# Entry into the experts: residual beside the last attention product, router by tokens, modulation on two engines

### What does this kernel compute?

```python
        # 384 tokens (128 context, 256 latent), D = 1024
        xp = xp + mp[2] * op                    # gated residual of the attention
        xs = xs + ms[2] * os_
        hp = modulate(rms_norm(xp, norm2_g[i]), mp[3], mp[4])
        hs = modulate(rms_norm(xs, norm2_g[i]), ms[3], ms[4])
...
def moe_swiglu(h, w_router, w1, w3, w2):
    b, s, d = h.shape
    t = h.reshape(b * s, d)
    logits = (t @ w_router).astype(F32)
    top_v, top_i = lax.top_k(logits, TOP_K)
    top_w = jax.nn.softmax(top_v, axis=-1)
    gates = jnp.sum(jax.nn.one_hot(top_i, N_EXPERTS, dtype=F32) * top_w[..., None], axis=-2).astype(t.dtype)
    out = jnp.zeros_like(t)
    for e in range(N_EXPERTS):
        out = out + gates[:, e:e + 1] * swiglu(t, w1[e], w3[e], w2[e])
    return out.reshape(b, s, d)
```

### What was edited?

In the last pair, gate and residual of the first seven pairs' sum are applied while the last product still runs, and each chunk of the last product is gated and added as it ends. The low split of weight chunk MOE + 1 moves from the last pair to behind the modulation. The normalised rows are turned into eight PSUM banks; ScalarE modulates the even blocks and VectorE the odd ones. The router takes the tokens as the stationary side and gives logits by token, block by block between the transposes, so that the turning back falls away. VectorE copies one of the three token chunks to `xn`, and the exponential's use moves behind the routing.

```diff
--- before.py
+++ after.py
...
@@ -290,7 +290,7 @@
             return sem(name), NORMS.index(q) * per + value
 
 
-        def norm_act(act, q, layer, n, before_, count, banks=(6, 7) * 4, between=None):
+        def norm_act(act, q, layer, n, before_, count, banks=(6, 7) * 4, between=None, blocks=range(DK)):
             for c in range(TC):
                 act.wait_ge(sem(before_), max(count, c + 1))
                 act.activation(xn[:, c, :], x[:, c, :], ACT.Square, scale=D ** -0.5,
@@ -302,7 +302,7 @@
             if layer == n == 0:
                 make_hi(act, PW1)
             act.wait_ge(sem("mods"), 8 * layer + 4 * n + 4)
-            for j in range(DK):
+            for j in blocks:
                 act.wait_ge(*of_norm(q, "turned", DK, j + 1))
                 for cond, a, b in ((1, 0, P), (0, P, T)):
                     act.activation(hf[:, j, a:b], ps[:, banks[j], a:b], ACT.Identity,
@@ -327,6 +327,7 @@
                 last.then_inc(sem("turned"), 1)
 
         MLA_BANKS = (6, 7, 0, 1) * 2
+        MOE_BANKS = (5, 6, 7, 0, 1, 2, 3, 4)
         CONV_BANKS = (2, 3, 6, 7, 0, 1, 6, 7)
         ADA_BANKS = ((5, 4), (6, 6), (7, 7), (2, 2), (6, 7), (0, 1))
         FFN_BANKS = (2, 3, 4, 5) * 2
@@ -811,12 +812,14 @@
             attend(NPAIR - 1, 1, more=False)
 
 
-            norm_act(act, "moe", 1, 1, "mla_x", 0)
-            act.wait_ge(sem("tok_turned"), 1)
-            for c in range(TC):
-                act.activation(xn[:, c, :].rearrange("p (k b a) -> p b a k", k=DK, b=DK),
-                               ps[:, 2 * c:2 * c + 2, :].rearrange("p u (b a k) -> p (u b) a k", b=DK // 2, k=DK), ACT.Copy)\
-                    .then_inc(sem("tok_made"), 1)
+            norm_act(act, "moe", 1, 1, "mla_x", 0, MOE_BANKS, blocks=range(0, DK, 2))
+            def token_views(c):
+                return (xn[:, c, :].rearrange("p (k b a) -> p b a k", k=DK, b=DK),
+                        ps[:, 2 * c:2 * c + 2, :].rearrange("p u (b a k) -> p (u b) a k", b=DK // 2, k=DK))
+
+            for c in (0, 2):
+                act.wait_ge(sem("tok_turned"), c + 1)
+                act.activation(*token_views(c), ACT.Copy).then_inc(sem("tok_made"), 1)
             act.wait_ge(sem("gap_made"), 1)
             act.activation(rt[:, 9, :, 1:2], rt[:, 9, :, 0:1], ACT.Exp).then_inc(sem("gap_exp"), 1)
 
@@ -1183,26 +1186,55 @@
                             o, e = ((0, P), (P, 4 * P), (4 * P, 7 * P))[c]
                             dve.tensor_scalar(pr[:, h, o:e], pr[:, h, o:e], st[:, 3 * h + c:3 * h + c + 1], None,
                                               ALU.mult).then_inc(sem("p_made"), 1)
+                def gated(c):
+                    return gate[:, 1 if c == 0 else 0, :]
+
+                def earlier(c, part):
+
+                    if part == 0:
+                        step(dve.tensor_tensor(yacc[:, c, :], yacc[:, c, :], gated(c), ALU.mult))
+                    else:
+                        step(dve.tensor_tensor(x[:, c, :], x[:, c, :], yacc[:, c, :], ALU.add))
+
                 if more:
                     make_lo(dve, out_chunk, L(3))
                     keys(n + 1, L)
+                else:
+                    dve.wait_ge(sem("att_y"), TC * n + 1)
+                    dve.wait_ge(sem("gate_in"), 96)
+                    earlier(0, 0)
                 for h in range(2):
                     dve.wait_ge(sem("p_turned"), at(2 * n + h + 1, L(2)))
                     dve.tensor_copy(pT[:, h, 512:7 * P], ps[:, 5 + 2 * h, 0:T]).then_inc(sem("pT_lo"), 1)
-                make_lo(dve, out_chunk + 1 if more else MOE + 1, L(3))
+                if more:
+                    make_lo(dve, out_chunk + 1, L(3))
+                else:
+                    earlier(1, 0)
+                    earlier(1, 1)
                 for h in range(2):
                     dve.wait_ge(sem("oT_hi"), at(2 * n + h + 1, L(2)))
                     dve.tensor_tensor(oTl[:, h, :], ps[:, 3 + h, 0:T], oTh[:, h, :], ALU.subtract).then_inc(sem("oT_lo"), 1)
                 if more:
                     query_sums(n + 1, L)
                     query_rotation(n + 1, L)
-                add_out(0)
-                if more:
+                    add_out(0)
                     query_scale(n + 1, L)
-                add_out(1)
-                if more:
+                    add_out(1)
                     make_lo(dve, out_chunk + 2, L(3))
-                add_out(2)
+                    add_out(2)
+                else:
+                    earlier(0, 1)
+                    earlier(2, 0)
+                    earlier(2, 1)
+                    for c in range(TC):
+                        if c < 2:
+                            dve.wait_ge(sem("out_made"), 2 * n + c + 1)
+                        else:
+                            dve.wait_ge(chunk_used, MOE)
+                        dve.tensor_tensor(yacc[:, c, :], ps[:, 2 * c:2 * c + 2, :].rearrange("p a b -> p (a b)"), gated(c),
+                                          ALU.mult).then_inc(sem("att_y"), 1)
+                        dve.wait_ge(sem("att_y"), TC * n + c + 2)
+                        dve.tensor_tensor(x[:, c, :], x[:, c, :], yacc[:, c, :], ALU.add).then_inc(sem("mla_x"), 1)
 
             keys(0, turns())
             dve.wait_ge(sem("tq_in"), 4 * 16)
@@ -1221,16 +1253,18 @@
                 step.end(NPAIR // 2 - 1)
             attend(NPAIR - 2)
             attend(NPAIR - 1, more=False)
-            dve.wait_ge(sem("att_y"), TC * NPAIR + 1)
-            dve.wait_ge(sem("gate_in"), 96)
-            residual(dve, step, "mla", lambda c: yacc[:, c, :])
+            dve.wait_ge(sem("mla_x"), TC)
 
 
             norm_dve(dve, step, "moe")
+            dve.wait_ge(sem("mods"), 16)
+            for j in range(1, DK, 2):
+                dve.wait_ge(*of_norm("moe", "turned", DK, j + 1))
+                for cond, a, b in ((1, 0, P), (0, P, T)):
+                    dve.tensor_scalar(hf[:, j, a:b], ps[:, MOE_BANKS[j], a:b], modA[:, 1, 1, cond, j:j + 1],
+                                      modv[:, 1, cond, 2, j:j + 1], ALU.mult, ALU.add).then_inc(sem("moe_modulated_odd"), 1)
+            make_lo(dve, MOE + 1)
             dve.wait_ge(sem("moe_const"), 6)
-            dve.wait_ge(sem("logit_rows"), 1)
-            dve.tensor_copy(lgT[:, :], ps[0:NE, 5, 0:T]).then_inc(sem("logit_copied"), 1)
-            dve.wait_ge(sem("logits_made"), 1)
             L, W, O1, O2, L2, GT, M, TMP = (rt[:, i, :, :] for i in range(8))
             stt = rt[:, 8, :, :]
             gap = rt[:, 9, :, :]
@@ -1240,9 +1274,11 @@
             def one(t, i):
                 return t[:, :, i:i + 1].to_broadcast(wide)
 
-            step(dve.tensor_copy(L, ps[:, 6, 0:TC * NE].rearrange("p (c e) -> p c e", c=TC)))
             for c in range(TC):
                 step(dve.tensor_scalar(rev[:, c, :], iota[:, 0:NE], -1.0, float(NE), ALU.mult, ALU.add))
+            dve.wait_ge(sem("logits_made"), 1)
+            dve.tensor_copy(L, ps[:, 5:8, 0:NE]).then_inc(sem("logits_read"), 1)
+            dve.wait_ge(sem("logits_read"), 1)
 
             def best(src, oh, m):
 
@@ -1257,10 +1293,9 @@
             best(L2, O2, 2)
             step(dve.tensor_tensor(M, O1, O2, ALU.add))
             dve.tensor_tensor(gap[:, :, 0:1], stt[:, :, 2:3], stt[:, :, 0:1], ALU.subtract).then_inc(sem("gap_made"), 1)
-            dve.wait_ge(sem("gap_exp"), 1)
-            step(dve.tensor_scalar(gap[:, :, 2:3], gap[:, :, 1:2], 1.0, None, ALU.add))
-            step(dve.reciprocal(gap[:, :, 3:4], gap[:, :, 2:3]))
-
+            dve.wait_ge(sem("tok_turned"), 2)
+            dve.tensor_copy(xn[:, 1, :].rearrange("p (k b a) -> p b a k", k=DK, b=DK),
+                            ps[:, 2:4, :].rearrange("p u (b a k) -> p (u b) a k", b=DK // 2, k=DK)).then_inc(sem("tok_made"), 1)
             dve.wait_ge(sem("ranked"), 1)
             rk = ps[:, 7, 0:TC * NE].rearrange("p (c e) -> p c e", c=TC)
             step(dve.scalar_tensor_tensor(out=R[:, :, :], in0=rk[:, :, 0:1], scalar=BIG, in1=M[:, :, 0:1], op0=ALU.add, op1=ALU.mult))
@@ -1291,6 +1326,9 @@
                 step(dve.tensor_tensor(TMP, W, chosen, ALU.mult))
                 step(dve.tensor_reduce(rowf[:, :, i:i + 1], TMP, AX, ALU.add))
             dve.tensor_copy(rows_of[:, :, :], rowf[:, :, :]).then_inc(sem("rows_made"), 1)
+            dve.wait_ge(sem("gap_exp"), 1)
+            step(dve.tensor_scalar(gap[:, :, 2:3], gap[:, :, 1:2], 1.0, None, ALU.add))
+            step(dve.reciprocal(gap[:, :, 3:4], gap[:, :, 2:3]))
 
             has, to, w = xj[:, 0, :, :], xj[:, 1, :, :], xj[:, 2, :, :]
             over = [P, NX, NE]
@@ -1733,22 +1771,28 @@
             attend(NPAIR - 1, 1, more=False)
 
 
-            norm_pe(pe, "moe")
+            def modulated(k):
+
+                pe.wait_ge(sem("moe_modulated_odd" if k % 2 else "moe_modulated"), 2 * (k // 2 + 1))
+
             pe.wait_ge(sem("att_y"), TC * NPAIR + 1)
+            norm_pe(pe, "moe", MOE_BANKS, range(4))
```

(24 more changed lines are left out.)

### What does the profiler show before the change?

The page is one execution under the profiler, slowest core; times in us unless marked ns, Lnnn a source line. Parts: engine busy times, 40 slices in busy tenths (PEclk is TensorE's granted clock), DMA queues, the critical chain, the costliest instruction groups (busy, mean ns, idle before and its releaser), DMA issues.

```text
span 1518.0 us, 18585 instructions
## 1 busy us (share of the span) xinstructions
PE 1380.8 (91%) x6639; PEld 1107.7 (73%) x6639; DVE 1054.2 (69%) x1351; ACT 750.3 (49%) x753; POOL 60.3 (4%) x97
## 2 busy tenths in 40 slices
PE   4999959999999979799999948899999999999983
PEld 1885436899999967687777735688787878878762
DVE  1586995433333366788888753878888888888864
ACT  2420253231313144556555524667777777777751
POOL 2000000400000001000000011000000000000001
PEclk8999989999999989799999977999999999999996
DMA  9888265994343323221222312989999999999963
GB/s 357 297 335 320 79 241 209 371 363 138 111 138 111 104 68 109 74 80 63 76 76 83 111 57 99 351 298 373 356 396 372 368 366 395 374 355 395 373 231 139
DMA packets 91161, 349.54 MB, mean 230 GB/s; under 512 B 6911, under 2 KB 43079, under 8 KB 61927
## 3 DMA queue, kind: packets, MB, share of 16 engines
q1 hardware_dynamic: 80672, 315.38, 56.2%
q0 software_dynamic: 8144, 26.52, 4.8%
q10 hardware_dynamic: 2295, 6.98, 1.2%
HBM read 324.01 MB, written 24.84 MB: 230 GB/s over the span
## 4 chain that ended last, share of the span: by engine, by line
PE 77%; DVE 12%; ACT 5%; issue 3%; DMA 1%; DVEq 0%; ACTq 0%; POOL 0%; POOLq 0%
PE ps L267 22%; PE ps L269 22%; PE ps L268 22%; DVE v L937 3%; DVE wl L251 2%; PE ps L1666 2%; ACT wh L245 2%; DVE hm L1321 2%; PE ps L1392 2%; PE ps L1697 1%; PE ps L1438 1%; PE ps L1670 1%; PE ps L326 1%; PE ps L1806 1%; DVE x L353 1%
## 5 line engine op out<-in xcount | busy, mean ns | idle before, releaser
L251 DVE TENSOR_TENSOR wl<-raw,wh 128x2048 fp32r<-128x2048 f32 x253 | 575.8, 2289 | 162.1 <-ACT wh L245 161.9
L245 ACT ACTIVATE wh<-raw 128x2048 fp32r<-128x2048 f32 x253 | 484.8, 1917 | 327.8 <-PE ps L269 274.7
L267 PE MATMUL ps<-wh,xgh 128*128 128x512 f32 x432 | 174.6, 404 | 5.5 <-DVE xgl L1311 5.5
L268 PE MATMUL ps<-wl,xgh 128*128 128x512 f32 x432 | 171.9, 398 | 0.0
L269 PE MATMUL ps<-wh,xgl 128*128 128x512 f32 x432 | 171.8, 398 | 0.0
L267 PE MATMUL ps<-hTh,wh 128*128 128x384 f32 x480 | 164.7, 343 | 0.0
L268 PE MATMUL ps<-hTl,wh 128*128 128x384 f32 x480 | 163.3, 340 | 0.0
L269 PE MATMUL ps<-hTh,wl 128*128 128x384 f32 x480 | 163.2, 340 | 0.0
L267 PE MATMUL ps<-wh,hgh 128*128 128x512 f32 x288 | 117.2, 407 | 10.4 <-DVE hgl L1327 6.4
L268 PE MATMUL ps<-wl,hgh 128*128 128x512 f32 x288 | 114.9, 399 | 0.0
L269 PE MATMUL ps<-wh,hgl 128*128 128x512 f32 x288 | 114.8, 399 | 0.0
(11 more groups left out here) (280 smaller groups left out, 2080.1 us busy)
## 6 DMA issues: line engine op xcount, KB each, us to landing
raw<-in_moe_w SPq DMA_DIRECT2D x180, 1024.0 KB, 6.0
raw<-in_ada_w SPq DMA_DIRECT2D x48, 1024.0 KB, 6.4
raw<-in_ffn_w SPq DMA_DIRECT2D x33, 1024.0 KB, 6.4
raw<-in_conv_pw SPq DMA_DIRECT2D x12, 1024.0 KB, 10.9
raw<-in_mla_wo SPq DMA_DIRECT2D x8, 1024.0 KB, 4.8
xs_dram<-hf POOLq DMA_DIRECT2D x14, 512.0 KB, 18.1
ys_dram<-hf POOLq DMA_DIRECT2D x14, 512.0 KB, 19.4
raw<-in_mla_wuq SPq DMA_DIRECT2D x8, 768.0 KB, 4.7
```

The costliest lines, as they stand in the source:

```text
L245: act.activation(wh[:, split_no(s) % HL, :], raw[:, s % RAW, :], ACT.Copy).then_inc(hi_made, 1)
L251: eng.tensor_tensor(wl[:, split_no(s) % HL, :], raw[:, s % RAW, :], wh[:, split_no(s) % HL, :], ALU.subtract).then_inc(lo_made, 1)
L267: nc.tensor.matmul(out_, sh, mh, start=start, stop=False)
L268: nc.tensor.matmul(out_, sh, ml, start=False, stop=False)
```

### What were the times without the change?

| | before |
|---|---|
| median of the runs, us | 1517.55 (1517.14 to 1518.44) |
| profiled execution: its own time, us | 1519.81 |
| its span, us | 1518.0 |
| TensorE busy in the span | 91% |
| VectorE, ScalarE busy | 69%, 49% |
| first transpose of the normalised rows, us | 909.00 |
| token transposes at 922 us, 16 of them | 1.97 us |
| three token copies on ScalarE (128x1024 each) from 925.36 us | 5.37 us |
| one low split of a weight chunk on VectorE | 2.28 us |
| first matmul of the experts, us | 942.91 |

### Faster or slower?

New time over old: 0.9938, so faster.

The changed kernel took 1509.42 us (1508.30 to 1509.65), the kernel before 1517.99 us beside it: 8.6 us less, a ratio of 0.9938 (95% interval 0.9921 to 0.9955). In a second set of runs it took 1508.40 us against 1518.83, a ratio of 0.9929 (0.9915 to 0.9942). The profiled execution after took 1509.65 us with a span of 1507.9. The profiled execution of before, 1519.81 us, lay 1.8 us above its median, so the two traces stand somewhat further apart than the medians do.

A forecast was written before the change was run, and what follows sets the result against it. The chain of waits on the serial stretch from last attention product to experts' first matmul was taken as the bound, savings passing on whole. 8.3 (residual, router) + 2 (selection) + 1.4 (gather), near 11.5 us off, gave 1506 us, range 1502 to 1511.

The forecast's parts named there:

- the residual leaving the chain of waits: After the last attention product: two VectorE operations remain of seven, the rest fits into idle time beside it, removing 6.1 us.
- Router and modulation: From first transposes to logits: logits ready near 916 against 924.3, 8.3 us earlier with the residual, 2.2 us behind it.
- the clock: In the router: TensorE's clock rises to full near 911 instead of 917, with records about 0.12 us instead of 0.24.
- Selection: From logits to gather: about 6 us instead of 8.1, with a copy on VectorE and the exponential's use later, saving 2 us.
- the token copies: In selection: three copies on ScalarE (5.37 us) and the exponential behind them held VectorE; one copy moves to VectorE.
- The gather: Before the experts: 8.1 us mostly at half clock, 5.3 at full; up to 2.8 us saved, half counted, 1.4.
- The way to a slower kernel that the forecast named: Half clock through router, token transposes and gather leaves 3 us; first expert matmuls at half lose more: 1519 us, slower 0.03.

### Why the time fell by 8.6 us, and where the forecast of 11.5 went wrong

The forecast was 1506 us (1502 to 1511); measured were 1509.42 us against 1517.99 before. The direction and the main term were right, and the sum was 1 to 3 us too large: 11.5 us were forecast, from terms that add up to 11.7, and 8.6 us came in the first set of runs, 10.4 in a second one. The intervals of the two ratios come to 7 to 12 and 9 to 13 us and do not by themselves exclude 11.5. The traces show the difference term by term: the way into the experts, from the end of the last attention product to the experts' first matmul, went from 47.77 to 37.40 us, 10.4 less.

**The main cause is the residual leaving the chain of waits.** The forecast was 6.1 us for it: two operations of VectorE behind the last product in place of seven, the rest in VectorE's idle time beside it. In the traces the first transpose of the normalised rows starts 7.89 us behind the end of the product in place of 13.86, 5.97 us less. With the residual alone added to the kernel before, the time was 1511.81 us against 1517.93, 6.1 us less (ratio 0.9965, 0.9953 to 0.9977). Nothing behind gave it back: from the experts' first matmul to the end both kernels take 575 us within half a microsecond. The queue of the weights, which could have taken it back, issued nothing in this stretch until 940.74 us in the kernel before, and one chunk (at 913.93 us) in the change.

**Router and modulation, forecast at 2.2 us behind the residual, gave 2.45** (15.34 to 12.89 us from first transpose to logits), but not in the forecast way, and that the two numbers agree is luck. The step that failed is the clock: the forecast had it rise near 911 and counted with the full clock from there on. It rose between 907 and 908, and fell again at 911 while the router ran. TensorE had a record in every microsecond there, 128 x 128 weight loads with 8 columns behind each; the records went from 0.12 to 0.20 us. The forecast did not reckon with a busy engine at 1.2 GHz. The Trainium skill ("TensorE: Matmul & The Clock Gate", section "What's actually happening") says that a gate lets through half or all of a 2.4 GHz clock according to how busy the engine has been recently; the two levels are those of this trace (0.50 and 1.00), but a stretch that counts as busy in the profile, 2.00 of 2.00 us, stood at 0.50 here.

That the router itself did this was shown by changing only its width: with 128 columns, 120 of them zeros, and the same 48 records and loads, the clock stayed at 1.00 through the router and the token transposes, and the kernel took 1505.14 us (ratio to before 0.9920, 0.9907 to 0.9934), 12.8 us below the kernel before, where the change took 8.6 and, in the second set, 10.4. That time is close to the forecast 1506 us, but not by the forecast's terms: residual, router, selection and gather gave 5.8, 4.7, 2.2 and 0.9 us there, where 6.1, 2.2, 2 and 1.4 were forecast.

**Selection, forecast at 2 us, gave 1.1** (8.09 to 6.99 us from logits to gather). The mis-sized step is the token copies: the 24 token transposes took 5.24 us at the half clock, so that VectorE waited 0.46 us for its chunk, and the last chunk reached ScalarE 1.35 us after its previous copy's end and was copied only by 923.6. With the router 128 columns wide and the clock held the same stretch took 5.88 us, 2.2 us less than before: the forecast's 2 us was the value at the full clock.

**The gather, forecast at 1.4 us (half of what the full clock would give), gave 0.85** (10.48 to 9.63 us from its start to the experts' first matmul). It ran 7.25 us in place of 8.11; about 3.4 us of it were at 0.50, where it was about 5.3 before (both estimated from the granted clock in windows of half a microsecond). Even with the wide router the clock fell again in the gather, which started after TensorE had waited 1.34 us for VectorE and took 7.22 us; what brought it down there was not tested. A gather at the full clock, 5.60 us where the forecast had 5.3, was seen in one execution only.

**The parts do not add.** With everything but the residual the kernel took 1517.45 us, no different from before (ratio 1.000, 0.9991 to 1.0010); with the same and the router 128 columns wide 1510.93 us against 1518.83 (0.9947, 0.9933 to 0.9961). So the new modulation, router and selection are worth close to 8 us by themselves if the clock is held, and nothing measurable if it is not. What remains open is why the medians without the residual differ by more than the one trace (way in 44.1 against 40.6 us, 3.6 us, where the medians, each against its own kernel before, differ by 7.4): the profiled execution with 8 columns was the shortest of its eleven, and the mean granted clock over the whole span, 0.952 in that execution and 0.948 to 0.955 in the others, does not settle it. With the old router by rows, in the changed kernel otherwise, it took 1508.11 us (0.9937, 0.9923 to 0.9952): the turn to a router by token with 8 columns by itself is worth nothing that can be measured.

The way to a slower kernel that the forecast named, the half clock through router, transposes and gather, came in part and took part of the gain. It left 8.6 us and not 3; in the trace the first 18 of the router's 48 records and the end of the gather ran at 1.00. The experts lost nothing: the clock was back at 1.00 from 929 us on and their first matmul started at 933.25. With the residual alone the clock was at 0.50 from 937 to 939 us, among the first matmuls of the experts, and the rest of the span still took 575.1 us.

### What carries over to other kernels?

At the end of an accumulation over groups, do gate and residual of all earlier groups while the last product runs, and leave two operations per chunk behind it: here 6.0 us off a serial stretch were 6.1 us off the kernel. When a small product is turned round so that the large operand becomes the stationary one, its time is that of weight loads (here 0.12 us a record at the full clock, with 8 columns and with 128); read the granted clock in windows of two microseconds through it and behind it, and size every term at both levels, as the loss stands also in the transposes that follow. Parts of a change that lie on one serial path should be run with and without each other, because here all but the residual was worth 0 or 8 us by what TensorE did in the router.

### What did the hardware show that was not expected?

TensorE's records covered the router wholly and the clock still fell to 1.2 GHz, in both traces of the change; the same records with sixteen times the columns took less time (30 in 3.51 us against 5.93). VectorE's permuted copy of 128x1024 out of PSUM took 1.92 us in the changed kernel, against 1.22 us for its gated product of the same size with one operand in PSUM.
